# Per-layer embedding in one sequence of gate products, with low parts on VectorE and the next projection's first products in the tail

## The edit

The sixteen gate products are put in one order that alternates between the two chunks from the fifth on; the first four transposes of normalized rows stand among them. VectorE follows that order with layer norm (now two passes over a tile with scalar and vector operands in place of three), row scaling, and the high and low parts of each tile and of the next chunk's quarters. The next projection's first four products stand after transposes 4 to 7, and `project_2` begins with the fifth. Gate values have four buffers in place of two. In both other tails the low parts move from GpSimd to VectorE, ahead of the tile's own normalization. The third and the sixth chunk of `project_2` use a buffer of their own for the high part, and the sixth is split at lag 20 of the convolution instead of 24. The stage after it clears two more buffers.

```diff
@@ -758,19 +753,29 @@
...
     x_high, w_high = m.R[3], [quarter(m.R[4], h) for h in range(2)]
-    wt.plan([8, 8])
-    base = wt.outs
+    ORDER = [(0, 0), (0, 1), (0, 2), (0, 3), (1, 0), (0, 4), (1, 1), (0, 5),
+             (1, 2), (0, 6), (1, 3), (0, 7), (1, 4), (1, 5), (1, 6), (1, 7)]
+    AHEAD = 12
+    wt.plan([AHEAD, 16 - AHEAD])
+    base, n0, split0 = wt.outs, wt.used, m.splits
+    V.early = tail
+    V.place(n0 + 2, base + 16, w_high[0])
+    tail.split_ahead(V, V.n0, lambda i: x_high[:, :, i * P:(i + 1) * P], w_high[0])
...
+            wt.load(sp, m.wbuf, following[0])
+            for i in range(6):
+                spill(i)
+            wt.load(sp, m.wbuf, following[1])
+            for i in range(6, NT):
+                spill(i)
...
+            def product(q):
+
+                c, g = ORDER[q]
+                pe.wait_ge(wt.bank_free, base + q + 1)
+                for k in range(NK):
+                    mm = split_products(m, pe, m.bank[:, (base + q) % NBANK, :], [t[:, k, g * P:(g + 1) * P] for t in (x_high, m.xT)],
+                                        [w[:, k, :] for w in (w_high[c], m.wbuf[:, (n0 + c) % 2])], k == 0, k == NK - 1)
+                mm.then_inc(wt.mm_done, 1)
+            pe.wait_ge(wt.loaded[n0 % 2], 16 * (n0 // 2 + 1))
+            TURN_BEFORE = {8: 0, 10: 1, 12: 2, 14: 3}
+            for q in range(16):
+                if q == 2:
                     turn_p()
-                if g == 3:
+                if q == 3:
                     pe.wait_ge(copied, 4)
                     modulation(0)
                     for n in range(3):
-                        ple_0(n)
-                if g >= 3:
-                    ple_0(g)
-            pe_split_chunk(pe, m, m.xT, x_high, w_high[0], m.splits, False, wait_before=first)
-            modulation(1)
-            ple_1 = ple(1)
-
-            def before(g):
-                ple_1(g)
-                tail.tensor_before(g)
-            pe_split_chunk(pe, m, m.xT, x_high, w_high[1], m.splits + 1, False, wait_before=before)
-            tail.tensor(pe)
+                        ple(n)
+                if q == 4:
+                    pe.wait_ge(m.split_done, split0 + 1)
+                if q == 5:
+                    modulation(1)
+                if q >= 3:
+                    ple(q)
+                if q in TURN_BEFORE:
+                    tail.turn(pe, TURN_BEFORE[q])
+                product(q)
+            wt.used += 2
+            wt.outs += 16
+            for n in range(4):
+                tail.turn(pe, 4 + n)
+                V.lead_tensor(pe, n)
...
+            split_weights(dve, m, n0 + 1, w_high[1])
+            m.splits += 1
+            for i in range(1, 5):
+                residual(dve, i)
             modulation(0)
-            for i in range(NT):
-                if i >= 2:
-                    residual(dve, i)
-                take(0, i)
-            modulation(1)
-            dve.wait_ge(m.gb_in, m.gb_count)
-            for i in range(NT):
-                take(1, i)
-                tail.vector(dve, i)
+            for q in range(4):
+                take(q)
+            dve.wait_ge(gb_in, 32)
+            def norm(i):
+                tail.norm(dve, i, gb[:, 0, :], gb[:, 1, :])
+            for q in range(4, 13):
+                c, i = ORDER[q]
+                take(q)
+                if q == 4:
+                    modulation(1)
+                if c == 1:
+                    norm(i)
+                    continue
+                tail.rows(dve, i - 4)
+                if i + 1 < NT:
+                    residual(dve, i + 1)
+                if i >= 6:
+                    tail.split_tile(dve, i - 6)
+            take(13)
+            tail.split_weights(dve, 0)
+            tail.split_weights(dve, 1)
+            norm(5)
+            tail.rows(dve, 4)
+            tail.split_tile(dve, 2)
+            take(14)
+            tail.split_weights(dve, 2)
+            tail.split_weights(dve, 3)
+            tail.split_tile(dve, 3)
+            norm(6)
+            tail.rows(dve, 5)
+            take(15)
+            norm(7)
+            tail.rows(dve, 6)
+            tail.rows(dve, 7)
+            for i in range(4, NT):
+                tail.split_tile(dve, i)
...
+            for q in range(5):
                 gate_out(q)
-            tail.scalar(act, lambda i: gate_out(NT + i + 1) if i + 1 < NT else None)
+            for i in range(4):
+                gate_out(5 + 2 * i)
+                tail.scalar_first(act, i)
+                if i >= 2:
+                    tail.scalar_copy(act, i - 2)
+                square(i)
+                gate_out(6 + 2 * i)
+            for i in range(4, NT):
+                tail.scalar_first(act, i)
+                if i < NT - 1:
+                    gate_out(9 + i)
+                tail.scalar_copy(act, i - 2)
+                square(i)
+            for n in range(3):
+                if n < 2:
+                    tail.scalar_copy(act, NT - 2 + n)
+                V.lead_scalar(act, n)
...
+    def split_weights(self, dve, j):
+        self.weights_to_high(dve, j)
+        self.weights_to_low(dve, j)
+
+    def split_tile(self, dve, i):
+        self.to_high(dve, i)
+        self.to_low(dve, i)
+
     def vector_after(self, dve, i):
-        if not self.splits_x:
-            return
-        if i >= 3:
-            self.to_high(dve, i - 3)
-        if 1 < i < 6:
-            self.weights_to_high(dve, i - 2)
-        if i == NT - 1:
+        if self.splits_x and i == NT - 1:
             for n in range(NT - 3, NT):
-                self.to_high(dve, n)
+                self.split_tile(dve, n)
                 self.lead.lead_vector(dve, n - NT + 3)
 
-    def gpsimd(self, pool):
+    def to_low(self, dve, i):
+        dve.wait_ge(self.x_high, i + 1)
+        low_part(self.m, dve, self.hi(i), self.tile(i)).then_inc(self.x_low, 1)
...
+            if self.splits_x:
+                if 1 < i < 6:
+                    self.split_weights(dve, i - 2)
+                if i >= 1:
+                    self.rows(dve, i - 1)
+                if i >= 3:
+                    self.split_tile(dve, i - 3)
...
+    def norm(self, dve, i, gain, offset):
+
+        m, x = self.m, self.m.X[:, i, :]
+        st, mv = m.stats[:, i % 2], m.mv[:, i % 2]
+        dve.bn_stats(st[:, 0, :], x[:, 0:HALF]).then_inc(m.dve_link.sem, 1)
+        m.dve_link.n += 1
+        m.dve_link(dve, dve.bn_stats(st[:, 1, :], x[:, HALF:D]))
+        dve.bn_aggr(mv[:, 0:2], st.rearrange("p a b -> p (a b)")).then_inc(self.stat_ready, 1)
+        dve.wait_ge(self.stat_ready, i + 1)
+        m.dve_link(dve, dve.scalar_tensor_tensor(x, x, mv[:, 0:1], gain, op0=ALU.subtract, op1=ALU.mult))
+        dve.wait_ge(self.root_ready, i + 1)
+        m.dve_link(dve, dve.reciprocal(mv[:, 3:4], mv[:, 2:3]))
+        dve.scalar_tensor_tensor(x, x, mv[:, 3:4], offset, op0=ALU.mult, op1=ALU.add).then_inc(self.x_ready, 1)
...
+class FirstProjection:
+
+    def __init__(self, m):
+        self.m, self.early = m, None
+
+    def place(self, n0, base, w_high):
+        self.n0, self.base, self.w_high = n0, base, w_high
+
+    def product(self, pe, n):
+        m, half, tile = self.m, n // 4, n % 4
+        pe.wait_ge(m.wt.bank_free, self.base + n + 1)
+        for k in range(NK):
+            w = [t[:, k, tile * P:(tile + 1) * P] for t in (self.w_high, m.wbuf[:, self.n0 % 2])]
+            v = [t[:, k, half * HALF:(half + 1) * HALF] for t in (self.x_high, m.xT)]
+            mm = split_products(m, pe, m.bank[:, (self.base + n) % NBANK, :], w, v, k == 0, k == NK - 1)
+        mm.then_inc(m.wt.mm_done, 1)
+
+    def lead_tensor(self, pe, n):
+        if n == 0:
+            pe.wait_ge(self.early.x_low, 4)
+            pe.wait_ge(self.early.w_low_done, 4)
+        self.product(pe, n)
...
-    x_high, w_high = m.X, [quarter(m.R[4], (c + 1) % 2) for c in range(5)] + [m.wbuf[:, (wt.used + 4) % 2]]
+    spare = m.extra[:].rearrange("p (k n) -> p k n", n=COLS)
+    x_high, w_high = m.X, [None, quarter(m.R[4], 1), spare, quarter(m.R[4], 0), quarter(m.R[4], 1), spare]
...
-            for c in range(6):
-                pe_split_chunk(pe, m, m.xT, x_high, w_high[c], split0 + 3 + c, c != 4, c == 0)
+            pe.wait_ge(V.early.x_low, NT)
+            for g in range(LEAD, 8):
+                V.product(pe, g)
+            wt.used += 1
+            wt.outs += 8
+            for c in range(1, 6):
+                pe_split_chunk(pe, m, m.xT, x_high, w_high[c], split0 + c, c != 4)
...
-            dve.wait_ge(m.spilled, 16 * NT)
-            split_first(dve, m, m.xT, x_high, n0, w_high[0])
...
-                if c >= 2:
-                    dve.wait_ge(wt.mm_done, base + 8 * (c - 1 if c < 5 else c))
+                if c == 4:
+                    dve.wait_ge(wt.mm_done, base + 16)
+                if c == 5:
+                    dve.wait_ge(wt.mm_done, base + 24)
...
-                if lag in (2, 12, 24):
-                    split({2: 3, 12: 4, 24: 5}[lag])
```

(172 more changed lines are left out.)

11 lines of the change are left out of this document (4 added, 7 removed).

## The program it belongs to

```python
# end of first_block
ple = (p[i] @ w_ple[i]) * jax.nn.sigmoid(x @ w_ple_gate[i])
x = layer_norm(DN_ALPHA * x + ple, ln3_g[i], ln3_b[i])
# second_block
h = _rms(x, g_pre_mix[l]) * (1.0 + sc_m) + sh_m
p = h @ w_in[l] + b_in[l]
...
x = x + gt_m * _rms(y, g_post_mix[l])
h = _rms(x, g_pre_ffn[l]) * (1.0 + sc_f) + sh_f
y = jnp.square(jax.nn.relu(h @ w_up[l])) @ w_down[l]
x = x + gt_f * _rms(y, g_post_ffn[l])
```

## Baseline

| | before |
|---|---|
| median of three runs (lowest to highest) | 3879.35 us (3878.61 to 3881.89) |
| profiled execution: its own time, its span | 3877.33 us, 3875.6 us |
| busy over the span: TensorE, VectorE, ScalarE, GpSimd | 93%, 56%, 25%, 12% |
| 1232 to 1262 us: TensorE busy of 30.00, granted clock | 24.01 us, 0.81 |
| 1350 to 1400 us: TensorE busy of 50.00, granted clock | 35.08 us, 0.94 |
| 1400 to 1412 us: TensorE busy of 12.00, granted clock | 4.17 us, 0.50 |
| 1412 to 1440 us: TensorE busy of 28.00, granted clock | 18.82 us, 0.78 |
| 1440 to 1500 us: TensorE busy of 60.00, granted clock | 60.00 us, 1.00 |
| 1600 to 1650 us: TensorE busy of 50.00, granted clock | 41.82 us, 0.93 |
| 1980 to 2000 us: TensorE busy of 20.00, granted clock | 14.72 us, 0.86 |

### Its profile

One profiled execution on the slowest core, in us unless ns is written; L12 is line 12 of the kernel. 1 busy time (PEld: TensorE's weight loads), 2 busy tenths in 40 slices (PEclk: granted clock), 3 DMA queues, 4 the chain that ended last, 5 costly groups with the idle time before them and its releaser, 6 DMA issues. The chain is left out here.

```text
span 3875.6 us, 43196 instructions
## 1 busy us (share of the span) xinstructions
PE 3620.8 (93%) x17211; PEld 2865.8 (74%) x17211; DVE 2177.3 (56%) x2952; ACT 978.4 (25%) x1986; POOL 463.1 (12%) x196
## 2 busy tenths in 40 slices
PE   7996899999998969987789999999999999989989
PEld 6663777888887758766678888887777777776587
DVE  6677376655667564989664444446333334445493
ACT  1566220000004241133250000003112223332462
POOL 0114033222330001413030000001100000000000
PEclk9998999999999989999899999999999999999999
DMA  4100222222222111110021111112112211233022
GB/s 162 33 23 22 76 97 80 80 80 113 85 84 96 45 68 44 44 55 22 26 78 44 65 43 43 43 60 109 61 44 85 79 64 71 95 142 135 23 66 76
DMA packets 137390, 267.61 MB, mean 69 GB/s; under 512 B 11680, under 2 KB 42516, under 8 KB 137236
## 3 DMA queue, kind: packets, MB, share of 16 engines
q1 hardware_dynamic: 137236, 265.50, 19.2%
HBM read 220.39 MB, written 45.09 MB: 69 GB/s over the span
## 5 line engine op out<-in xcount | busy, mean ns | idle before, releaser
L130 PE MATMUL banks<-region_parts 128*128 128x512 f32 x2714 | 1086.5, 400 | 43.5 <-DVE weight_chunks_parts L124 21.0
L132 PE MATMUL banks<-region_parts,weight_chunks_parts 128*128 128x512 f32 x2112 | 827.0, 392 | 0.0
L131 PE MATMUL banks<-weight_chunks_parts,region_parts 128*128 128x512 f32 x1984 | 777.9, 392 | 0.0
L132 PE MATMUL banks<-region_parts 128*128 128x512 f32 x1632 | 640.2, 392 | 0.0
L130 PEld LDWEIGHTS banks<-region_parts 128*128 128x128 f32 x2714 | 514.7, 190 | 157.4 <-DVE weight_chunks_parts L124 21.8
L132 PEld LDWEIGHTS banks<-region_parts,weight_chunks_parts 128*128 128x128 f32 x2112 | 398.7, 189 | 84.9
L131 PEld LDWEIGHTS banks<-weight_chunks_parts,region_parts 128*128 128x128 f32 x1984 | 376.5, 190 | 80.4 <-issue 4.1
L131 PE MATMUL banks<-region_parts 128*128 128x512 f32 x1082 | 423.2, 391 | 0.0
L466 ACT ACTIVATE region<-constants 128x512 f32<-128x512 f32 x128 | 81.2, 634 | 1224.4 <-DVE constants L461 1224.4
L132 PEld LDWEIGHTS banks<-region_parts 128*128 128x128 f32 x1632 | 309.3, 189 | 65.7
L130 PE MATMUL banks<-region_parts,extra_parts 128*128 128x512 f32 x864 | 343.9, 398 | 3.9 <-POOL region_parts L124 3.0
(11 more groups left out here) (389 smaller groups left out, 4861.1 us busy)
## 6 DMA issues: line engine op xcount, KB each, us to landing
weight_chunks<-in_w_in SPq DMA_DIRECT2D x19, 2048.0 KB, 8.2
weight_chunks<-in_w_up SPq DMA_DIRECT2D x16, 2048.0 KB, 8.3
weight_chunks<-in_w_down SPq DMA_DIRECT2D x16, 2048.0 KB, 7.8
extra<-in_w_ada SPq DMA_DIRECT2D x16, 1536.0 KB, 10.9
x_spill<-region SPq DMA_DIRECT2D x32, 512.0 KB, 2.9
weight_chunks<-in_w_out SPq DMA_DIRECT2D x8, 2048.0 KB, 8.0
region<-x_spill SPq DMA_DIRECT2D x32, 512.0 KB, 6.7
f_spill<-region SPq DMA_DIRECT2D x64, 256.0 KB, 2.0
```

The costliest lines, as they stand in the source:

```text
L130: pe.matmul(out, m.parts(lhs[0]), m.parts(rhs[0]), start=first, stop=False)
L131: pe.matmul(out, m.parts(lhs[0]), m.parts(rhs[1]), start=False, stop=False)
L132: return pe.matmul(out, m.parts(lhs[1]), m.parts(rhs[0]), start=False, stop=last)
```

## Measured

Run time went down by 1.2%.

| | before | after |
|---|---|---|
| median of four runs (lowest to highest) | 3879.72 us (3878.61 to 3881.89) | 3833.98 us (3833.3 to 3835.95) |
| ratio, 95% interval | | 0.9882 (0.9867 to 0.9896) |
| profiled span | 3875.6 us | 3834.2 us |
| busy: TensorE, VectorE, ScalarE, GpSimd | 93%, 56%, 25%, 12% | 94%, 57%, 25%, 10% |

What follows compares the result with a forecast made beforehand. TensorE, 93% busy, was taken to bound the kernel nearly everywhere. Gains of 30 us (seam and gate products), 10 (sixth chunk) and 8 (two tails) made 48, less about 2 for new small waits: 3833 us, range 3820 to 3853.

Steps and rivals of the forecast that it cites:

- The seam: From the last gate product until the projection's first four products are done: about 31 us instead of 57, 26 us gained.
- The gate products: In the gate, ahead of its last product: interleaving its two halves takes about 4 us of waits out.
- The earlier split of the projection's sixth chunk: In the projection: own buffer and earlier place remove TensorE's 8.2 us wait and some slow clock, 10 us gained.
- The two tails: In two later tails: low parts on VectorE cut a tile from 9.0 to about 8.1 us, 4 us gained each.
- new small waits: No place named: about 2 us lost to new small waits, taken off the summed gains.

## Review

### Why the prediction was right in its sum, and where its terms were wrong

The kernel was forecast at 3833 us, 3820 to 3853, and took 3833.98. The main cause of the 45.7 us is that TensorE no longer stands still between the gate and the next projection, because the projection's first four products now stand between the last transposes of the gate's stage. That it idled there, and nothing in its arithmetic, was the cost: from the last gate product to the take of the projection's fifth product (ScalarE reads it out of its bank) 61.0 us passed before and 36.0 after, 25.0 us less. With these four products alone put back behind the last transposes, the kernel took 3853.88 us, 19.9 us more, and this stretch 55.6 us. So their place gives four fifths of it, and the split by tiles, the earlier loads and the shorter norm the rest.

Point by point:

- *The seam, from the last gate product to the projection's first ones, gives 26 us.* Measured 25.0, and 26 in the forecast's own terms: until the first four products were done, 55.6 us passed before (57 were estimated) and 29.7 after (31). VectorE's order was followed with the durations of the trace, and tile 3's low part was foreseen about 5 us behind the last gate product; the first of the four products started 3.4 us behind it (1395.68 against 1392.31).
- *The gate products get 4 us shorter.* This step failed. They took 152.4 us, against 150.2, and 150.9 to 152.3 in the four other kernels with the same order. I had looked at VectorE's load only. The wait was ScalarE's: its copies of a tile stood behind the sigmoid of a product that TensorE had not made yet, and TensorE's next transposes needed those copies ahead of a product. Twice this cost 2.15 and 0.68 us, and each time the granted clock then was at its lower level of 1.2 GHz for most of 3 us (0.50 from 1341 to 1344 us, 0.57 from 1361 to 1364 us). With the copies alone moved ahead of that sigmoid the kernel took 3823.72 us, 10.3 us less than the changed kernel, and the gate products 142.9 us, 7.3 less than before: the 4 us were there to be had, and more, but not in the order that was written.
- *The earlier split of the projection's sixth chunk gives 10 us.* Measured 10.5 in the trace, and 11.5 us came back when its old buffer and place alone were restored (3845.44 us).
- *The two tails, with low parts on VectorE, give 4 us each.* The mechanism was right and the size was off: 8.6 us at the first, 5.8 us at the second with the feed-forward ahead of it. The term was VectorE's time for each tile, 9.02 us forecast to become 8.1, and it became 8.07. The term that was too small is what this saves TensorE. Its waits in the first tail shrank by 5.7 us, from 9.9 to 4.2, and not by 4, and the clock was left out: it stood at 0.86 from 1980 to 2000 us before, and at 1.00 from 1909 to 1982.8 us, the first tail, after. When the low parts stayed on VectorE but the old order was put back, the kernel took 3850.77 us, 16.8 us more; when the new order stayed but the low parts went back to GpSimd, it took 3850.5 us, 16.5 us more. Each undid the gain: the two stretches, 14.4 us shorter with the change, took 17.5 and 14.0 us more again in those traces.
- *About 2 us of new small waits.* The profiled run lost 0.8 us ahead of the gate, 1.5 us in the stage behind the projection, and 4.0 us behind the third block's begin. Of the 1.5 us the change itself made 1.3: that stage clears two more buffers on GpSimd, and eight operations of VectorE beside it took 3.58 us in place of 2.29, in all six kernels with the change. The 4.0 us lie in the last 290 us of the kernel, in code that the change doesn't touch, and there it is the clock in the main, as the next rows show for half of them.

So the sum was right because misses cancelled: the gate fell 6.2 us short and the tails came out 6.4 us over. The losses elsewhere (0.8, 1.5 and 4.0 us) are more than the 2 us set aside, which is why the spans give 41.4 us; the medians, at 45.7 us, lie nearer the forecast than the trace's own sum does. A like sum on another kernel would not be safe to 1 us.

The late loss, by windows of the last stage at the same work, 3658 to 3664 us of the kernel before, then 3614.5 to 3620.5 us of the kernel after:

```profile
3658.00:3664.00 6.00, 5.55 (x32) 4.91 (x32) 3.98 (x13) 2.18 (x6) 0.00 (x0) 0.82 0.68 172
```

```profile
3614.50:3620.50 6.00, 4.70 (x16) 4.16 (x17) 2.70 (x9) 1.95 (x6) 0.00 (x0) 0.50 0.60 170
```

TensorE idles 2.33 us a little ahead in both, and then once more for ScalarE, 0.45 us before and 1.44 us after. After, the clock is at the lower level for the whole stretch and 16 matmuls are done where 32 were. Here 2.1 us are lost. The other 1.9 were lost just ahead: from 3590 to 3600 and 3600 to 3610 us of the kernel before the clock was 0.93 and 0.90, and 0.89 and 0.77 over the same work after. From the third block's begin to the end all six kernels with the change took 1139.0 to 1140.9 us, the one profile of before 1135.3. That it comes with the change is thus repeated; that the clock is the reason is read from these windows and was not tried by a run, and why the clock fell at other places than before stays open. The 4.3 us between the gains by medians (45.7) and by spans (41.4) warn that part of it may be the one profile of before.

### What to carry to other kernels

Where one stage follows another, list what the first product of the next stage needs (one tile's parts, one quarter of the weights) and put that product between the last transposes of this stage: here this gave 20 us, and finer splits without it only 5. When products are put in a new order, follow every in-order engine through it, the lightly loaded one too: the copies of two tiles, placed behind an activation that they didn't need, cost 10 us on an engine that is 25% busy. And when work goes from GpSimd to VectorE, look for time in which VectorE waits: here the move and the new place were worth 14 us by the traces and about 16.5 by the runs together, and nothing apart.

### What the runs showed of the hardware

A wait of about 2 us on TensorE can cost more afterwards, but need not: behind 2.15 us of idle time, a half set of transposes and 0.68 us more, the clock stood at 0.50 from 1341 to 1344 us and at 0.57 from 1361 to 1364 us of the changed kernel. In three other kernels with the same order of the gate both waits came just so, and the clock fell behind only one of the two (with the tails' old order it was 1.00 from 1340 to 1348 us, with the sixth chunk's old split 1.00 from 1355 to 1372 us). Their gate products took 150.9 to 151.8 us in place of 152.4. A GpSimd low part that took 2.4 us held up two kinds of VectorE operations that began beside it, the scaling of rows (2.72 us against 0.75) and the multiply with a gain (3.43 against 1.28). Eight small `TENSOR_SCALAR` operations of VectorE took 3.58 us while GpSimd cleared four buffers, 2.29 us while it cleared two, and 1.66 us with no clearing beside them. And from the third block on, where no edit touched anything, all six kernels with the change took 3.7 to 5.6 us longer than the one profile of the kernel before.
